# Products without a use between the last modulation tiles, three weight tiles moved out of the ring, and changed waits and order in attention

## The edit

The three early tiles get places of their own in scratch memory and are loaded right after the 25th tile of the ring; they leave the ring, and their copies to HBM are issued at ring tiles 34, 36 and 38. TensorE makes 16 products of 256 columns after each of six of the last seven modulation tiles, and 12 before `early_part(3)`; nobody reads them. In attention, ScalarE's mark for "keys of this head are ready" is no longer moved by the value parts; on VectorE, for the group of 1024 tokens, the copies of values that sit in PSUM bank 4 and the halo columns of the fourth branch come after the block's maximum instead of before it.

```diff
+        def early_v(s):
+            return vw(SCR + (42 + 4 * s) * KB, BF16, 2048)
...
+        ADA_EARLY = 24
+        EARLY_W = (("win", 0, 0, WBLK["ckv"]), ("win", 0, 0, WBLK["ckv"] + 1), ("kpe", 0, 0))
...
                 for b, (name, c, th) in enumerate(EARLY):
                     key = (0, 0, name, c, th)
-                    n = wt(win_key(0, 0, name, c))
-                    wv = wslot(n).rearrange("p (k m) -> p k m", k=16)
+                    s = EARLY_W.index(win_key(0, 0, name, c))
+                    wv = early_v(s).rearrange("p (k m) -> p k m", k=16)
                     if q == 0:
+                        pe.wait_ge(d_early[s], "w")
...
                     if q == 3:
                         ins.then_inc(*pe_tile.up(key))
-                        w_last[n] = (pe_tile, key)
...
+            def spin(n):
+
+                for _ in range(n):
+                    t.matmul(psum[:, 7 * 512 + 256:8 * 512], lhsT=early_v(0)[:, 0:128], rhs=hT_v(0, 0, 0, 256), start=True, stop=True)
...
             ada(0, ADA_FIRST[6], (0,))
-            for name, c, th in EARLY:
-                place(win_key(0, 0, name, c))
...
             for q in range(3):
                 early_part(q)
-            ada(0, ADA_FIRST[6], (1, 2, 3))
-            ada(0, ADA_FIRST[7])
+            for q in (1, 2, 3):
+                ada(0, ADA_FIRST[6], (q,))
+                spin(16)
+            for q in range(4):
+                ada(0, ADA_FIRST[7], (q,))
+                if q < 3:
+                    spin(16)
             for i in (6, 7):
                 ada_turn(0, ADA_FIRST[i], brow0_v(i))
+            pe.wait_ge(dve_tile, ("adat", 0, ADA_FIRST[6]))
+            spin(12)
             early_part(3)
...
+            def early_load(s):
+                pool.h.dma_start(out=early_v(s), in_=weight_source(EARLY_W[s])[0]).then_inc(*d_early[s].up("w", 16))
+
+            def early_copy_out(s):
+                wkey = EARLY_W[s]
+                what = (0, (wkey[0],) + wkey[3:])
+                place[what] = sum(1 for q in place if q[0] == 0)
+                early[what] = s
+                pool.wait_ge(d_early[s], "w")
+                pool.h.dma_start(out=wcopy[0][place[what]], in_=early_v(s)).then_inc(*d_ecopy[s].up("c", 16))
...
                 pool.h.dma_start(out=wslot(n)[:, 0:size], in_=src).then_inc(*w_in_slot[n % NW].up(wkey, 16))
-                while behind < n - (8 if n < 38 else 5) + 1:
+                if n == ADA_EARLY:
+                    for s in range(3):
+                        early_load(s)
+                if 34 <= n < 40 and n % 2 == 0:
+                    early_copy_out((n - 34) // 2)
+                while behind < n - (8 if n < 35 else 5) + 1:
...
                     evict(kTn_v(g, h, at, at + m), key, n=m)
+                else:
+                    return
                 act_tile.at[(l, g, "headk", h)] = act_tile.n
...
+                if not prev:
+                    for s in range(3):
+                        act.wait_ge(d_ecopy[s], "c")
                 for th in range(gs.NH):
                     inverse_root(rv_v(g, th), (l, g, "qsum", th), (l, g, "qln", th), (l, g, "qrr", th), 512)
...
+                def late_part(kind, bank):
+                    return gs.GEN and kind == "V" and bank == 4
...
                     for kind, at_, bank in parts:
-                        head(l, g, h, kind, at_)
+                        if not late_part(kind, bank):
+                            head(l, g, h, kind, at_)
...
+                def after_maximum(i):
+                    if not gs.GEN:
+                        return
+                    h, parts = head_parts(gs, i)
+                    for kind, at_, bank in parts:
+                        if late_part(kind, bank):
+                            head(l, g, h, kind, at_)
+                    for e in range(*d_units(gs, i)):
+                        halo_tokens(*d_unit(gs, e))
...
                         d.tensor_reduce(out=smax[:, s0:s0 + gs.R], in_=src, axis=AX.X, op=ALU.max, negate=True).then_inc(*dve_tile.up((l, g, "mx", i)))
+                    if 1 <= i <= n_it:
+                        after_maximum(i - 1)
```

More of the change, by code:

```diff
@@ L164, in build_program @@
         d_side = [S(f"d_side{i}") for i in range(6)]
+        d_early = [S(f"d_early{i}") for i in range(3)]
+        d_ecopy = [S(f"d_ecopy{i}") for i in range(3)]
         w_cast = S("w_cast")
@@ L918, in pool_program @@
         def pool_program():
-            place, came = {}, {}
+            place, came, early = {}, {}, {}
             seen = behind = last = 0
+            def early_load(s):
[7 more added lines that the diff above has]
+                pool.h.dma_start(out=wcopy[0][place[what]], in_=early_v(s)).then_inc(*d_ecopy[s].up("c", 16))
             def kept(wkey):
@@ L947, in pool_program @@
                     what = (wkey[1], (wkey[0],) + wkey[3:])
-                    pool.wait_ge(w_copied[came[what] % NW], worder[came[what]])
+                    if what in early:
+                        pool.wait_ge(d_ecopy[early[what]], "c")
+                    else:
+                        pool.wait_ge(w_copied[came[what] % NW], worder[came[what]])
                     src = wcopy[wkey[1]][place[what]][:, 0:size]
@@ L1415, in tokens, with halo_tokens @@
                     ins.then_inc(*dve_tile.up(key))
-                    if th == gs.NH - 1:
+                def halo_tokens(name, c, th):
+                    if name == "glua" and th == gs.NH - 1:
                         if gs.GEN:
@@ L2045, in build_program @@
         sigs = [pe_tile, act_tile, dve_tile, d_rope, d_invc, d_last, w_cast] + w_in_slot + w_copied + d_const + d_x + d_mask + d_cache + d_kvo
-        sigs += d_us + d_u + d_yn + d_rb + d_res + d_yo + d_nx + d_fx + d_fy + d_side
+        sigs += d_us + d_u + d_yn + d_rb + d_res + d_yo + d_nx + d_fx + d_fy + d_side + d_early + d_ecopy
         build_program.plan = {q.name: q.at for q in sigs}
```

## The computation

```python
def reference(...):
    for l in range(DEPTH):
        mod = jax.nn.silu(c) @ w_ada[l] + b_ada[l]            # modulation: 6144 columns
        shift, scale, gate = jnp.split(mod, 3, axis=-1)
        h = rms_norm(y, norm_w[l]) * (1 + scale) + shift
        out, kv = mixer(h, p, cache, rope)
        y = y + gate * out
    return rms_norm(y, final_norm_w)

def mixer(h, p, ctx_kv, rope):
    proj = h @ p['w_in']                                       # q_a, kv_a (with the rotary key), gates, branch inputs
    q = rms_norm(q_a, p['q_norm_w']) @ p['w_qb']
    c_kv = rms_norm(kv_a[..., :KV_LORA], p['kv_norm_w'])
    kv_up = kv_all[..., :KV_LORA] @ p['w_kvb']
    y_a = block_attention(qf, k, v) * jax.nn.silu(g_a)         # 8 heads, blocks of 128 queries
    ...                                                        # y_b, y_c, y_d: convolutions, pooling
    return jnp.sum(gates * (branches @ w_bproj), axis=2) @ p['w_out'], new_kv
```

## Where the time went without the edit

| | before |
|---|---|
| median of 3 runs | 4893.55 us |
| lowest, highest | 4891.53, 4994.66 us |
| the profiled execution's own time | 4892.7 us |
| its span, slowest core | 4891.7 us |
| spans of the 8 cores | 4882.9 to 4891.7 us |
| TensorE busy | 4747.2 us (97%) |
| VectorE, ScalarE, GpSimd busy | 2090.1, 1215.5, 738.4 us |
| chain that ended last, TensorE | 94% of the span |
| chain that ended last, DMA | 3% of the span |
| granted clock, mean of the cores | 0.991 to 0.992 |

### One profiled run, no edit

How to read it: one execution, slowest core, us unless ns; L and a number is a source line. 1 busy time by engine, 2 the same in 40 slices (tenths; PEclk the granted TensorE clock), 3 DMA queues, 4 the chain that set the end, 5 groups by cost and what they waited for, 6 DMA issues and landing times.

```text
span 4891.7 us, 68644 instructions; the slowest of 8 cores (4882.9 to 4891.7 us)
## 1 busy us (share of the span) xinstructions
PE 4747.2 (97%) x25020; PEld 2281.9 (47%) x25020; DVE 2090.1 (43%) x3430; ACT 1215.5 (25%) x2049; POOL 738.4 (15%) x1398
## 2 busy tenths in 40 slices
PE   2899999999999999999999999999999999999998
PEld 1355554444444445544444555544444444554445
DVE  4256656542222233653234665645222224365324
ACT  2245522111111123222113553221111112322111
POOL 1111111111111111111111011111111110111110
PEclk7999999999999999999999999999999999999999
DMA  9957779788888876676595443887777777546865
GB/s 198 180 116 149 137 153 196 170 167 182 184 173 193 187 217 168 183 210 190 151 240 129 107 101 84 170 187 162 162 161 159 157 151 219 151 153 196 245 196 139
DMA packets 326777, 828.29 MB, mean 169 GB/s; under 512 B 97944, under 2 KB 111384, under 8 KB 326192
## 3 DMA queue, kind: packets, MB, share of 16 engines
q0 software_dynamic: 192288, 693.98, 63.2%
q1 hardware_dynamic: 134160, 129.91, 8.8%
HBM read 856.80 MB, written 259.78 MB: 228 GB/s over the span
## 4 chain that ended last, share of the span: by engine, by line
PE 94%; DMA 3%; DVE 1%; issue 1%; ACT 1%; SPq 0%; POOL 0%; DVEq 0%; ACTq 0%; POOLq 0%
PE psum L495 45%; PE psum L508 26%; PE psum L692 9%; PE psum L844 6%; DMA arena<-w_ada 2%; PE psum L645 2%; PE psum L646 1%; PE psum L655 1%; PE psum L744 1%; PE psum L871 1%; DMA arena<-w_in 1%; DVE smax L1475 1%; DMA arena<-x 0%; PE psum L541 0%; PE psum L551 0%
## 5 line engine op out<-in xcount | busy, mean ns | idle before, releaser
L495 PE MATMUL psum<-arena 128*128 128x512 bf16 (+1 forms) x10656 | 2253.0, 371 | 0.8 <-DVE ssum L1490 0.8
L495 PEld LDWEIGHTS psum<-arena 128*128 128x128 bf16 x10656 | 1023.8, 98 | 1207.1 <-issue 11.3
L508 PE MATMUL psum<-arena 128*128 128x512 bf16 x5952 | 1303.4, 380 | 6.4 <-DMA arena<-w_in 6.4
L1273 DVE TENSOR_TENSOR arena<-psum,arena 128x512 f32<-128x512 f32 (+1 forms) x564 | 389.2, 691 | 1642.8 <-PE psum L495 1419.6
L975 ACT ACTIVATE arena<-psum 128x512 f32<-128x512 f32 (+2 forms) x832 | 483.9, 591 | 2169.4 <-PE psum L495 1555.5
L508 PEld LDWEIGHTS psum<-arena 128*128 128x128 bf16 x5952 | 580.5, 98 | 700.5 <-issue 17.7
L1273 DVE TENSOR_TENSOR arena<-arena 128x512 f32<-128x512 f32 (+8 forms) x1022 | 652.2, 654 | 171.7 <-DMA arena<-x 49.1
L692 PE MATMUL psum<-arena 128*128 128x512 bf16 x2304 | 523.1, 379 | 0.0
L952 POOL DMA_DIRECT2D arena<-wcopy x406 | 214.9, 530 | 1214.9 <-PE psum L495 605.6
L952 POOL DMA_DIRECT2D arena<-w_in x300 | 160.3, 534 | 1520.7 <-PE psum L495 735.6
L692 PEld LDWEIGHTS psum<-arena 128*128 128x128 bf16 x2304 | 218.9, 98 | 234.7
(11 more groups left out here) (99 smaller groups left out, 2004.5 us busy)
## 6 DMA issues: line engine op xcount, KB each, us to landing
wcopy<-arena POOLq DMA_DIRECT2D x366, 512.0 KB, 12.5
arena<-wcopy POOLq DMA_DIRECT2D x366, 512.0 KB, 4.8
arena<-w_in POOLq DMA_DIRECT2D x300, 512.0 KB, 11.2
arena<-w_ada POOLq DMA_DIRECT2D x96, 512.0 KB, 15.5
arena<-w_bproj POOLq DMA_DIRECT2D x64, 512.0 KB, 8.4
arena<-scr SPq DMA_DIRECT2D x128, 256.0 KB, 8.7
arena<-w_out POOLq DMA_DIRECT2D x48, 512.0 KB, 10.7
arena<-x SPq DMA_DIRECT2D x80, 256.0 KB, 12.6
```

What stands on the lines that cost most here:

```text
L495: ins = t.matmul(out, lhsT=a, rhs=b, start=(i == 0), stop=(i == len(pairs) - 1))
L508: ins = t.matmul(bk(b), lhsT=wv[:, k, :], rhs=hT_v(g, k, *sl(th)), start=(k == 0), stop=(k == 15))
L1273: d.tensor_tensor(out=out, in0=x, in1=y, op=op).then_inc(*dve_tile.up(key))
```

## Measured

The kernel needs nearly the same time, 0.44% less.

| | before | after |
|---|---|---|
| median | 4891.5 us (5 runs) | 4871.6 us (4 runs: 4871.19 to 4872.67) |
| ratio, 95% interval | | 0.9956 [0.9942, 0.997] |
| span of the slowest core | 4891.7 us | 4870.4 us |
| TensorE busy | 4747.2 us | 4753.1 us |
| chain that ended last, TensorE | 94% | 96% |

A forecast was written before the change was run, and what follows sets the result against it. TensorE, busy for 97% of the span, was taken to bound the kernel; 10 us at the start plus 10 us in attention made 20 us off 4892, or 4872 us, range 4860 to 4887.

The forecast's parts named there:

- The query tile's wait: First stage: with early tiles out of the ring, the first query tile lands before it is needed, minus 6.4 us.
- The 128 query products at full clock: First stage: these products, 29.55 us before, would take some 28.0 us at full clock, minus 1.5 us.
- The two modulation turns and the last 24 early products: First stage at full clock: turns (3.58 us) take about half, early products 5.3 instead of 7.00; minus 1.7 us each.
- read about 1.3 us later: First stage: useless products, 10.5 us in waits holding slightly less, delay reading the last modulation tile about 1.3 us.
- minus 6 for the mark: Attention: of 8.6 us of score-product waits for ScalarE evictions the mark no longer includes, 6 us go.
- minus 4 for the exponentials: Attention: half of the score products' 8.4 us of waits for exponentials, which follow the maximum, goes, 4 us.
- Moved copies and halos cost nothing on TensorE: Attention: the moved copies and halos are small and cost nothing on TensorE.
- The strongest way to the other side: Half clock makes 108 useless products 23 us against some 15 of waits; late values hold bank 4: 4898 us.

The follow-up runs named there:

- the order alone: Changed kernel with ScalarE's mark for the keys put back as before, VectorE's order, early tiles and useless products kept: 4875.1 us, ratio 0.9953.
- The attention part alone: Kernel before with only the attention changes (mark for the keys, late value copies and halo columns), first stage as before: 4881.1 us, ratio 0.9965.
- the mark alone: Changed kernel with VectorE's attention order put back, the mark for the keys, early tiles and useless products kept: median 4881.0 us, ratio 0.9985.

## Afterwards

### Why the prediction was right, and where a step of it was not

The time was forecast as 4872 us and is 4871.6. The forecast had 10 us in the first stage and 10 us in attention. In the profiled executions, as means over the cores, the stretch up to the end of the first query products is 9.0 us shorter (60.2 to 51.2), and the attention of the 1024-token group 12.1 us (370.2 to 364.2 in layer 0, 352.3 to 346.2 in layer 1); together that is 21.1 of the 21.2 us by which the mean span fell. So the two gains are real, and that the sum comes within 1 us of the time is partly luck, since the misses below run against each other. The main cause in the first stage is the move of the three early weight tiles out of the ring: with them put back the kernel takes 4881.4 us. In attention it is the order of VectorE, with the block's maximum ahead of late copies and halo columns (7.5 to 8 us), and behind it ScalarE's mark for ready keys, which no longer waits for the value parts (4.1 to 4.7 us).

- **The query tile's wait, minus 6.4 us: right for the slowest core.** While the early tiles sat in the ring, GpSimd stood 36.77 us before it could ask for the first query tile (at 158.49 us), and TensorE waited for it, 6.43 us on the slowest core and 5.0 as a mean over the cores. Now it is asked for at 109.55 us and the wait is gone. With the tiles, and the turn of their copies to HBM, put back and all else changed, the kernel takes 4881.4 us: 9.8 us of the 20 hang on this move. That the mean is 1.4 us under the term goes far to explain why the first stage gives 9 us and not 10.
- **The 128 query products at full clock, minus 1.5 us: nearly right in size** (mean 29.7 to 27.6 us, counted to the start of the next group), but it belongs to the move of the tiles: without any product that nobody reads the 128 take 27.6 us as well, and with these products but the tiles in the ring they take 29.7.
- **The two modulation turns and the last 24 early products, minus 1.7 us each by the clock: nearly right** (turns 3.58 to 2.05 us; early products 7.4 to 5.8 us as means from first to last). These do come from the products without a use: with only these taken out, the turns take 3.58 and the early products 7.4 us again, and the granted clock from 140 to 160 us is 0.59 instead of 1.00 (slowest core).
- **The cost of those products, "read about 1.3 us later": the step that failed.** Against the kernel before it looks right: 12.1 us to the turns became 13.4. But that compares with tiles that landed late. With the early tiles out of the ring, the last modulation tile is asked for 12 us earlier (106.31 against 118.30), and without the products the turns begin after 10.2 us. So the products cost 3.25 us on the path, where seven groups of modulation products and six of useless ones take 13.4 us together, and give back 3.2 us by the clock (1.56 from the turns up to the last early products, 1.61 in them, their waits included). The net is nothing: without them the kernel takes 4872.3 us against 4871.6, within the scatter. The prediction missed both the term of about minus 1.9 us, modulation tiles that land earlier, and the same amount more of cost, and the two cancelled in its sum. With half of the products the path to the turns is 10.5 us, and the kernel takes 4870.5 us; the mean over the cores of their spans falls by 2.1 us.
- **Attention, minus 6 for the mark and minus 4 for the exponentials: sum 2 us short, split wrong.** The 8.6 us of waits for the mark are worth 4.1 to 4.7 us (two attention stretches, one part put back at a time), since a wait of 3.3 us before the tail transposes turns up behind them. The order, forecast at half of 8.4 us, is worth 7.5 to 8 us. Waits for exponentials fall from 8.4 to 3.1 us, which is 5.3; the 2 to 3 us beyond go with the 15 waits that are gone. In layer 1 on one core the order alone gives 3.8 us, 2.7 of them idle time and 1.1 TensorE's busy time, with the same products and 7 waits fewer; the forecast had no term for this. The attention part alone brings the kernel to 4881.1 us. Whether the late copies or the late halo columns bring the maximum forward isn't settled, as they were moved together.
- **"Moved copies and halos cost nothing on TensorE": nearly right.** The new wait before the tail transposes, 14 times at most 0.6 us, is 3.3 us in all. With the mark alone, and the copies where they were, it stands at 3.0 us; with the order alone, and the copies late, it is absent. So it comes with the mark, and the late copies add at most 0.3 us.

The strongest way to the other side, a clock that stays at half during the useless products and a PSUM bank held by the late copies, did not happen. The granted clock was 1.00 from 140 to 160 us, with the products behind the early ones without a gap, and with the order alone no new wait of TensorE shows. Its 4898 us is not the sum of what it names: 23 - 15 us of cost less the 6.4 us gained make 4894, and no row gives the other 4 us.

On two points the Trainium skill and this trace can be set side by side. "TensorE: Matmul & The Clock Gate", section "What's actually happening", has activity release the throttle; the trace agrees, with 1.00 in the stretch where TensorE was kept busy and 0.57 where it was not. The same page, section "Back-to-back issue gap", has a gap of N/2.4 + 2.5 ns at full clock for products by themselves, 109 ns for 256 columns; the 16 products of 1.92 us, the last of them 0.27 us long, are (1.92 - 0.27)/15 = 0.110 us apart, so the trace agrees.

### What to carry to other kernels

A tile that is used in two parts with a late second part is costly in a ring: it holds its slot, and through the in-order issuing queue it holds every load behind it; look for the issuing engine's longest wait (here 36.77 us), not only at the consumer's (6.43 us). Filler products that keep the clock up pay only in idle time that is surely there: reckon their cost against when the data would land in the changed kernel, not in the old one. And the size of a wait in the list is not its price: another wait can stand behind it (8.6 us of waits gave back under 5), and many short ones cost more than they list (5.3 us in 15 waits gave back 7.5 to 8). Put one part back at a time, and compare idle and busy time of the same stretch.

### What the runs showed of the hardware

- With 16 products of 256 columns behind each group of four, the granted clock was 1.00 from 140 to 160 us on the slowest core, and the turns took 2.05 us on every core. With 8 per group it went with the landing of the last tile: granted clock over 120 to 160 us 0.96 on five cores, 0.90 on two and 0.86 on one, and the turns took 2.05 to 2.44 us on the five cores that reached them within 10.4 us, and 2.86 to 3.58 us on the three that took 10.7 to 11.2.
- The profile's waits leave out what a break in TensorE's stream costs besides: a product of 512 columns is listed with 0.38 us while the next starts 0.22 us after it, so by this estimate 0.16 us per break.
- In the profiled execution of the changed kernel TensorE was busy for 98% of the span of the slowest core, and all eight cores had a mean granted clock of 0.993 to 0.994. The Trainium skill, "TensorE: Matmul & The Clock Gate", section "Seeing it yourself", has a die fall to 13/16 of the clock once three of its cores run dense matmuls; in this execution the measurement differs, and it decides.
